# Attention of a two-layer trunk: maxima ahead of normalising, the turns a step later, and 16 of 88 gate blocks moved to the last nine steps

### What does this kernel compute?

```
for l in range(2):                                  # 512 latent + 128 context tokens, width 1024
    h = rms_norm(x) * (1 + scale) + shift
    z = h @ w_in                                    # queries, keys, values of four mixers, and the merge gates
    y_a = softmax(q k^T / 8) v                      # 4 heads of 64, two to a key head
    y_c = softmax(q1 k1^T) v - lam * softmax(q2 k2^T) v      # 4 heads, then a norm
    y_b, y_d = two chunkwise gated linear attentions
    x = x + g1 * (sum_n sigmoid(gates_n) * (y_n @ w_branch_n)) @ w_out
    x = x + g2 * conv_ffn(rms_norm(x) ...)
```

### Which lines change?

Three orders are changed together, for every group. TensorE now turns the maps of group g-2 in step g, directly behind scores(g), where it turned the first map of g-1 at the end of the step and the second one of g-2 behind the scores. ScalarE copies the first turned map of g-2 ahead of the exponentials of g. VectorE takes the maxima of g ahead of normalising g-1. The table of gate blocks per step is new: 2, 4, 2, then four times 3, 3, 4, 3, 3, then seven steps of 2, two of 1 and one of 0, where it was 2, 6, 2, 6 in turn until the 88 blocks were used up in step 21.

```diff
-GATE_FILL, FIRST_FILL = ((1, 1), (1, 5), (0, 2), (4, 2)), 8
+FIRST_FILL = 8
+GATE_FILL = [(0, 2), (1, 3), (0, 2)] + 4 * [(0, 3), (1, 2), (0, 4), (1, 2), (0, 3)] + 7 * [(1, 1)] + 2 * [(0, 1)] + [(0, 0)]
...
-    return min(2 * N_EARLY, (FIRST_FILL + sum(sum(GATE_FILL[i % 4]) for i in range(g))) // KT)
+    return min(2 * N_EARLY, (FIRST_FILL + sum(sum(GATE_FILL[i]) for i in range(g))) // KT)
...
                 def gate_fill(g, n):
-                    for _ in range(GATE_FILL[g % 4][n]):
+                    for _ in range(GATE_FILL[g][n]):
                         next(gates, None)
...
                     if g < NG:
                         scores(g)
+                    turn(g - 2, 0)
+                    gate_fill(g, 0)
                     turn(g - 2, 1)
                     weigh(g - 3)
-                    gate_fill(g, 0)
-                    turn(g - 1, 0)
                     gate_fill(g, 1)
...
                     gates_kept(halves_before(g))
-                    keep_turned(g - 2, 1)
+                    keep_turned(g - 2, 0)
                     if g < NG:
                         exponentials(g)
-                    keep_turned(g - 1, 0)
+                    keep_turned(g - 2, 1)
...
                         early_lo(early)
                         early += 1
+                    if g < NG:
+                        maxima(g)
                     if g % NS == 5:
                         outputs(g // NS, 0)
                     if g > NS and g % NS == 3:
                         outputs(g // NS - 1, 1)
                     if g:
                         normalise(g - 1)
-                    if g < NG:
-                        maxima(g)
```

### What did one profiled run look like?

How to read it: one execution, slowest core, us unless ns; L and a number is a source line. 1 busy time by engine, 2 the same in 40 slices (tenths; PEclk the granted TensorE clock), 3 DMA queues, 4 the chain that set the end, 5 groups by cost and what they waited for, 6 DMA issues and landing times.

```text
span 2564.5 us, 50362 instructions
## 1 busy us (share of the span) xinstructions
PE 2447.3 (95%) x22010; PEld 2287.8 (89%) x22010; DVE 1363.9 (53%) x2104; ACT 928.4 (36%) x1294; POOL 2.2 (0%) x6
## 2 busy tenths in 40 slices
PE   5999998999999999999989999979999999999998
PEld 4899776888999999999989997768899989999998
DVE  4134466886754555553241436668775654554621
ACT  4245564322143433342143545542222443333410
POOL 0000000000000000000000000000000000000000
PEclk8999997999999999999999999989999999999999
DMA  8654111222244222223344421112222622222221
GB/s 274 203 164 148 37 45 32 53 53 53 62 149 132 68 81 75 72 62 87 84 140 140 132 82 34 53 32 52 55 64 77 210 57 82 67 82 60 68 75 68
DMA packets 323606, 228.52 MB, mean 89 GB/s; under 512 B 17952, under 2 KB 317024, under 8 KB 322656
## 3 DMA queue, kind: packets, MB, share of 16 engines
q1 hardware_dynamic: 317584, 211.32, 28.2%
q10 hardware_dynamic: 5840, 14.51, 1.7%
HBM read 215.44 MB, written 10.35 MB: 88 GB/s over the span
## 4 chain that ended last, share of the span: by engine, by line
PE 83%; DVE 11%; issue 3%; ACT 2%; DMA 1%; SPq 0%; DVEq 0%; ACTq 0%
PE PS L703 21%; PE PS L704 21%; PE PS L705 21%; DVE RING_split L1788 2%; PE PS L913 2%; PE PS L928 2%; PE PS L944 2%; PE PS L880 1%; PE PS L727 1%; PE PS L1023 1%; DVE BIG L1976 1%; PE PS L821 1%; PE PS L882 1%; PE PS L881 1%; PE PS L823 1%
## 5 line engine op out<-in xcount | busy, mean ns | idle before, releaser
L703 PE MATMUL PS<-HH_split,WHI_split 128*128 128x320 f32 x3168 | 995.9, 314 | 19.1 <-DVE HL_split L1763 8.6
L705 PE MATMUL PS<-HH_split,RING_split 128*128 128x320 f32 x3136 | 973.1, 310 | 0.0
L704 PE MATMUL PS<-HL_split,WHI_split 128*128 128x320 f32 x2912 | 905.3, 311 | 0.0
L703 PEld LDWEIGHTS PS<-HH_split,WHI_split 128*128 128x128 f32 x3168 | 599.8, 189 | 32.2 <-issue 23.3
L705 PEld LDWEIGHTS PS<-HH_split,RING_split 128*128 128x128 f32 x3136 | 592.8, 189 | 0.0
L704 PEld LDWEIGHTS PS<-HL_split,WHI_split 128*128 128x128 f32 x2912 | 552.1, 190 | 0.3
L1788 DVE TENSOR_TENSOR RING_split<-RING,WHI_split 128x1024 fp32r<-128x1024 f32 (+2 forms) x204 | 274.8, 1348 | 473.7 <-ACT WHI_split L1520 235.7
L704 PE MATMUL PS<-ZT_split,WHI_split 128*128 128x320 f32 x1216 | 376.9, 310 | 0.0
L704 PEld LDWEIGHTS PS<-ZT_split,WHI_split 128*128 128x128 f32 x1216 | 229.1, 188 | 0.0
L1520 ACT ACTIVATE WHI_split<-RING 128x1024 fp32r<-128x1024 f32 x88 | 93.3, 1060 | 290.3 <-PE PS L705 290.3
L1795 DVE TENSOR_TENSOR RING_split<-RING,WHI_split 128x1024 fp32r<-128x1024 f32 x52 | 62.3, 1223 | 234.9 <-ACT WHI_split L1245 234.8
(11 more groups left out here) (234 smaller groups left out, 3293.8 us busy)
## 6 DMA issues: line engine op xcount, KB each, us to landing
RING<-in_w_in SPq DMA_DIRECT2D x96, 512.0 KB, 4.1
RING<-in_w_up SPq DMA_DIRECT2D x88, 512.0 KB, 5.0
RING<-in_w_ada SPq DMA_DIRECT2D x80, 512.0 KB, 6.3
RING<-in_w_down SPq DMA_DIRECT2D x32, 384.0 KB, 3.4
RING<-in_w_in SPq DMA_DIRECT2D x40, 256.0 KB, 3.4
RING<-in_w_down SPq DMA_DIRECT2D x32, 320.0 KB, 3.9
RING<-in_w_out SPq DMA_DIRECT2D x16, 512.0 KB, 4.6
ZT<-in_w_ada SPq DMA_DIRECT2D x8, 1024.0 KB, 9.9
```

What stands on the lines that cost most here:

```text
L703: release(pe.matmul(out, w_hi, hi[:, a:b], start=begin, stop=False), fresh and a == 0)
L704: pe.matmul(out, w_hi, lo[:, a:b], start=False, stop=False)
L705: ins = pe.matmul(out, w_lo, hi[:, a:b], start=False, stop=end)
```

### How long did it take before?

| | before |
|---|---|
| median of 3 runs | 2565.3 us |
| profiled execution, its span | 2566.29 us, 2564.5 us |
| PE, DVE, ACT busy | 95%, 53%, 36% |
| PE busy in 300 to 400 us of the trace | 96.3 of 100 us |
| PE busy in 420 to 440 us, granted clock | 16.22 of 20 us, 0.57 |
| first score matmul L913 of layer 0 | 290.2 us |
| maxima of a group with 768 keys, L1889 | 1.82 us |
| reciprocal, L1901, L1902 of a group | 0.17, 0.68, 1.02 us |
| turn of one map of 768 keys, L928 | 0.8 to 0.9 us |
| weigh, L944, values and cached values | 1.09 and 0.61 us |

### What did the forecast say?

TensorE, busy 96%, sets most steps, the loop from scores to next scores the rest; 24 steps at 145 to 148 us, some 15 us more a layer, tail near zero: 2565 + 30 = 2595 us, range 2572 to 2609.

### What happened to the run time?

Run time went up by 2.1%.

The changed kernel took 2621.26 us (median of 4 runs, 2618.79 to 2624.99) against 2565.93 us before: 1.0214 of the time, 95% interval 1.0201 to 1.0228, so 55 us slower. It lies above the range of 2572 to 2609 us.

A forecast was written before the change was run, and what follows sets the result against it.

The forecast's parts named there:

- the clock: Half clock: counted only in the tail, where a busier TensorE may shorten the stretch at 0.57 by 3 us or more.
- the tail behind the steps: After the 24 steps: 16 blocks cost about 6 us at full clock, partly in idle time; near zero in sum.
- The four waits: In the attention steps: exponentials behind a copy, turns sharing one buffer, a later weight's rest, and halves ending inside steps.
- the copies between two turns: Both turns of a group share one buffer: eight steps wait about 0.9 us for a copy, about 5 us.
- the blocks' wait for the weight's rest: Steps 3, 8, 13, 18, 23: normalising, about 1.9 us, precedes the rest; blocks start 6.1 to 6.5 us in, about 10 us.
- the blocks' wait for the copy of a half: Steps 5, 10, 15, 20: halves end inside; the next block waits for a copy behind the exponentials, about 4 us.
- The exponentials behind a copy: Every step: exponentials follow a copied turn; 5.0 us from scores to their end in such a step, 4.7 without.
- the 6.2 us of moved blocks: 14 blocks of 0.44 us leave the 24 steps, saving at most 6.2 us a layer.

### Why was the prediction wrong?

The forecast was slower, at 2595 us; the time was 2621.3 us. Its direction and its waits were right. The step that failed is the clock: the prediction counted every step of the attention at full speed, so it put the half clock in the steps at nothing, and it was worth about 13 us. A second term, the tail behind the steps, was put near zero and measured 6.5 us. The 24 steps of layer 0 were to take 145 to 148 us and took 156.6 us.

**The main cause** of the 55 us is the new order of turns and copies. With the new table of gate blocks alone the kernel took 14.3 us more than before; with the turns and their copies moved a step later as well, 45.2 us more; with the maxima moved ahead of normalising too, 55.3 us more. The new orders with the old table alone took 50.4 us more, so the parts overlap and do not add up. So 14, 31 and 10 us, each known to some 5 us, hold for this order of adding; the turns and copies alone, with the old table and the old order on VectorE, were not run. Behind the 31 us stand two things that the trace shows. The exponentials of each step wait for the copy of a turned map, so that the scores wait longer for them. And the two turns of a group follow each other into one buffer, so that TensorE stands still for up to 0.99 us eight times a layer (6.3 us, 1.0 us before). Waits are only part of it: between the kernel with the table alone and the one with turns and copies moved as well, TensorE stands still 12 us more in the steps of both layers, and is busy 14 us longer with about as many matmuls, at mean clocks of 0.94 and 0.90 for 0.94 and 0.97.

**The four waits**, right. The prediction put the copies between two turns at 5 us a layer, the blocks' wait for the weight's rest at 10 us, the blocks' wait for the copy of a half at 4 us. The exponentials behind a copy got no figure of their own; its total of 15 us, less the 6.2 us of moved blocks, leaves them 2 us. TensorE's waits in layer 0 grew by 5.3, 8.8, 4.5 and 2.7 us. Taking off the 6.2 us leaves 15 us a layer, as forecast. With useless matmuls in its long waits, so that the clock stayed up in all steps but one, steps 1 to 23 took 144.7 us in either layer against 126.8 and 127.7 us before: 17 to 18 us more, of which some 1.5 us are the one fall of the clock that was left.

**The clock in the steps**, the term that was missing. The prediction counted the half clock in the tail alone, where the profile before showed it, and took all steps at full speed without giving a reason. But the new waits brought it into the steps: the mean granted clock in them fell from 1.00 and 0.98 to 0.93. Behind a wait of 3.49 us for the weight's rest the four score matmuls took 2.08 us for 1.13 us, and the step behind it 8.0 us, where a step of the same kind at full clock took 6.7 us. Filling TensorE's long waits with useless matmuls, with orders and table kept, brought the clock back to 0.99 and 0.98 and made the kernel 13 us faster (+42.5 us instead of +55.3 us). So the half clock was about 13 of the 55 us, or somewhat more, as one fall a layer was left. The Trainium skill, page "TensorE: Matmul & The Clock Gate", section "Why this matters for your kernels", advises against idle gaps between bursts of matmuls; this case agrees, and adds that shorter waits close together did the same: with the weight's rest made sooner the clock fell behind waits of 0.78 and 1.34 us. It adds too that the same waits need not: one step with waits of 1.34 and 0.99 us kept its full clock in layer 0 (7.4 us) and lost it in layer 1 (9.8 us).

**The tail**, forecast at nothing. The prediction set 6 us for the moved blocks (it says 16; 14 of them lie in the tail, the 14 that left the steps) against idle time filled and a clock that comes back. The clock did come back (0.50 to 0.91 in layer 0, 0.65 to 0.89 in layer 1), but the tail still grew by 2.5 and 4.0 us. That is 6.5 us of the 55. With TensorE kept busy ahead of it the tail grew by 1.9 and 2.5 us only, so some 2 us of the 6.5 are a half clock that the last long wait of the steps brings into the tail. What makes the rest is open.

**The sum**, in the profiled executions, both layers: 35 us in the steps that stay when TensorE is kept busy (17.9 and 17.0), 11.5 us in the steps that go then (5.2 and 6.3), 6.5 us in the tails, 53 us in all, the difference of the spans. The 35 us still hold one fall of the clock a layer, in a step that took 8.0 and 7.9 us and 6.4 us at full clock. So an estimate from these figures is 32 us of waits and 14 to 15 us of half clock in the steps. The prediction had 30, 0 and 0 for waits, half clock in the steps and tails.

**The maxima ahead of normalising**, right in kind. The prediction charged it only for what it did to the weight's rest. Nothing was won by it: before, normalising was over in most steps when the scores came, and VectorE waited for TensorE ahead of the maxima (16 times, 15.4 us in the steps of layer 0). It put 1.4 to 1.9 us of normalising in front of the weight's rest, on which blocks wait. With the old order on VectorE the changed kernel was 10 us faster; with the rest alone moved ahead of normalising, 9.7 us faster. In the latter the waits for the rest fell from 11.5 to 5.2 us in layer 0, and part of the gain went to a half clock in step 20, 11.0 us for 8.3 us.

**The halves that end inside a step**, right. With the table altered so that each half ends with a step, the kernel was 11.4 us faster, where the waits are 4.5 us a layer, 9 us in all; the 2.4 us between are less than the intervals of the two times allow to tell.

**The single repairs can't be ranked.** Each of three edits, the old order on VectorE, the rest ahead of normalising and the halves that end with a step, won about 10 us (10.1, 9.7 and 11.4 us). They were not combined, and which of them is worth more can't be told: the difference of two such times is known to some 5 us, and a fall of the clock that moves to another step takes or gives 2 to 3 us.

What else was not tried: the exponentials ahead of the copies with the turns left a step later, which would part the two effects of the turns' order; the trace shows both, but not what each is worth alone.

### What carries over to other kernels?

When work is moved away from the engine that sets the pace, count not only the waits that appear but what they do to its clock: here some 16 us a layer of new waits, net of the moved blocks, brought about 7 us a layer more of half-speed matmuls (estimated above). A shared buffer between two producers' steps, and a small task queued behind a long one on a helper engine, are the places to look first when an order is changed. Blocks that fill gaps should be placed so that what they themselves wait for (a copy, a weight's rest) is made before the step reaches them.

### What did the runs show of the hardware?

Useless matmuls can make a kernel faster. 115 of them a layer, in waits that stayed, took the granted clock of the steps from 0.93 to 0.99 and 0.98, and 13 us off the kernel.

A gain on one wait can come back as a half clock elsewhere: with the wait of 2.61 us in step 18 of layer 0 shortened to 0.78 us, the clock stayed up there and fell in step 20, which took 11.0 us for 8.3 us. Step 20 took 11.0 us in layer 1 as well. What is won by taking out one wait is then not read from that wait alone.

The same waits in the same step can come with a fall of the clock or without one. In the changed kernel the waits of step 8 were 1.34 and 0.99 us in layer 0, with the clock at 1.00, and 1.35 and 0.99 us in layer 1, with the clock at 0.66; the step took 7.4 and 9.8 us.
